# One decoder layer on one core: where the two halves of eight modulation products stand among the attention groups

**Trace summary.** The page is one execution under the profiler, slowest core; times in us unless marked ns, Lnnn a source line. Parts: engine busy times, 40 slices in busy tenths (PEclk is TensorE's granted clock), DMA queues, the critical chain, the costliest instruction groups (busy, mean ns, idle before and its releaser), DMA issues.

```text
span 758.4 us, 11131 instructions
## 1 busy us (share of the span) xinstructions
PE 733.1 (97%) x4235; PEld 461.4 (61%) x4235; DVE 409.3 (54%) x942; ACT 205.7 (27%) x418; POOL 170.1 (22%) x193
## 2 busy tenths in 40 slices
PE   7999999999999999999999999989999999999986
PEld 5445465688766656887888444656555555555542
DVE  4124399999999999620254225875332222222235
ACT  5012253405467867003000011222111111111112
POOL 2031011050000000056400004553333333333210
PEclk9999999999999999999999999999999999999999
DMA  8973054023156354565232842369999999999988
GB/s 340 421 264 98 0 219 153 22 113 116 61 203 254 149 191 179 183 215 177 71 112 89 345 176 92 141 248 354 420 426 425 424 425 423 426 426 421 424 339 334
DMA packets 29385, 187.72 MB, mean 248 GB/s; under 512 B 7264, under 2 KB 8352, under 8 KB 17936
## 3 DMA queue, kind: packets, MB, share of 16 engines
q1 hardware_dynamic: 18880, 164.98, 54.2%
q0 software_dynamic: 9536, 19.72, 7.8%
q10 hardware_dynamic: 912, 2.26, 0.8%
HBM read 180.89 MB, written 16.13 MB: 260 GB/s over the span
## 4 chain that ended last, share of the span: by engine, by line
PE 78%; DVE 9%; DMA 8%; issue 2%; ACT 1%; SPq 1%; POOL 1%; DVEq 0%; POOLq 0%; ACTq 0%
PE psum L810 24%; PE psum L1301 14%; PE psum L777 12%; PE psum L1315 7%; DMA arena<-in_experts 5%; PE psum L724 3%; PE psum L1294 2%; DMA ring<-in_stream 2%; PE psum L670 2%; DVE arena L2283 1%; DVE arena L2281 1%; DVE arena L2282 1%; PE psum L653 1%; PE psum L1308 1%; PE psum L908 1%
## 5 line engine op out<-in xcount | busy, mean ns | idle before, releaser
L810 PE MATMUL psum<-hT,ring 128*128 128x260 f32 x640 | 143.2, 384 | 2.0 <-DVE sstat L2367 2.0
L810 PEld LDWEIGHTS psum<-hT,ring 128*128 128x128 f32 x640 | 120.7, 190 | 23.8 <-issue 3.6
L1784 ACT ACTIVATE arena<-psum 128x512 f32<-128x512 f32 (+10 forms) x127 | 68.2, 573 | 226.3 <-PE psum L810 71.3
L777 PE MATMUL psum<-ring,hT 128*128 128x512 f32 (+1 forms) x256 | 93.1, 517 | 0.0
L777 PEld LDWEIGHTS psum<-ring,hT 128*128 128x128 f32 x256 | 47.4, 190 | 41.8 <-issue 32.6
L1301 PE MATMUL psum<-ring,arena 128*64 128x256 f32 x608 | 69.0, 379 | 2.0 <-DMA ring<-in_experts 1.2
L1315 PE MATMUL psum<-arena 128*64 128x512 f32 x280 | 67.8, 605 | 0.8 <-issue 0.8
L1716 POOL DMA_INDIRECT expert_rows<-arena,router x34 | 34.4, 1013 | 139.8 <-DVE arena L2783 127.5
L1301 PEld LDWEIGHTS psum<-ring,arena 128*64 128x64 f32 x608 | 43.9, 137 | 31.1 <-issue 10.1
L2776 DVE COPY arena<-psum 128x128 f32<-128x128 f32 x35 | 10.2, 291 | 95.3 <-PE psum L1308 95.2
L2068 ACT ACTIVATE arena<-psum 64x256 f32<-64x256 f32 x35 | 13.3, 380 | 169.4 <-PE psum L1301 169.4
(11 more groups left out here) (398 smaller groups left out, 956.6 us busy)
## 6 DMA issues: line engine op xcount, KB each, us to landing
ring<-in_stream SPq DMA_DIRECT2D x21, 2048.0 KB, 8.9
ring<-in_experts SPq DMA_DIRECT2D x16, 2048.0 KB, 17.9
arena<-in_experts SPq DMA_DIRECT2D x32, 1024.0 KB, 22.4
arena<-in_experts SPq DMA_DIRECT2D x11, 2048.0 KB, 22.5
hT<-in_experts SPq DMA_DIRECT2D x5, 2048.0 KB, 20.3
ring<-expert_rows SPq DMA_DIRECT2D x8, 512.0 KB, 6.7
ring<-in_stream SPq DMA_DIRECT2D x2, 1280.0 KB, 6.4
arena<-in_x_prompt SPq DMA_DIRECT2D x4, 512.0 KB, 5.4
```

The source lines that it names most:

```text
L777: mm = pe.matmul(psum[:, b, 0:width], hT[:, k, t * P:(t + 1) * P], w[:, k, :], start=(k == 0), stop=(k == KD - 1))
L810: mm = pe.matmul(psum[:, b0 + s, 0:HALF], w[:, k, f * P:(f + 1) * P], rhs[:, k, s * HALF:(s + 1) * HALF], start=(first and k == 0), stop=( ...
L1784: ins = act.activation(out, in_, func, scale=scale)
```

**Old kernel.**

| | us |
|---|---|
| median of 3 runs (lowest, highest) | 760.98 (760.39, 765.49) |
| the profiled execution's own time | 760.19 |
| its span in the profile | 758.4 |
| TensorE busy over the span | 733.1 (97%) |
| VectorE busy | 409.3 (54%) |
| ScalarE busy | 205.7 (27%) |
| GpSimd busy | 170.1 (22%) |

**Task.**

```python
mod = jax.nn.silu(c) @ w_ada + b_ada                    # six terms of 1024 columns each
q, k, v, qi, ki, wi, u, vg, gates = jnp.split(h @ w_in, offsets, axis=-1)
gate_attn, gate_gmlp = jnp.split(jax.nn.sigmoid(gates), 2, axis=-1)
...
s = einsum('bqhgd,bqkhd->bqhgk', qg, k_sel) * HEAD_DIM ** -0.5
p = softmax(where(valid, s, -inf))
o = einsum('bqhgk,bqkhd->bqhgd', p, v_sel)
...
x = x + gate1 * ((gate_attn * (attn @ w_proj_attn) + gate_gmlp * (gm @ w_proj_gmlp)) @ w_out)
x = x + gate2 * moe(rms_norm(x) * (1 + scale2) + shift2)
```

**Patch.** In groups of odd number the first half of the modulation product is issued ahead of the gate block and no longer behind it. The second half is issued behind the second tile of turned probabilities (behind the only one where qb is 0), and no longer behind the last; for qb 0 and 1 this is the same place as before. The lists of the other engines are as they were.

```diff
                     banks.filled(mm, ("probsT", g, c))
-                ada_half(4 + g, 6 + (qb + 1) % 2, 1)
+                    if c == min(qb, 1):
+                        ada_half(4 + g, 6 + (qb + 1) % 2, 1)
                 if jp == 0:
                     banks.begin(pe, ("att", qb), 6 + qb % 2)
...
             for g in range(N_GROUPS):
-                gate_block(g + 1)
+                if g % 2 == 0:
+                    gate_block(g + 1)
                 ada_half(4 + g, 6 + (g // 2 + 1) % 2, 0)
+                if g % 2:
+                    gate_block(g + 1)
                 if g + 1 < N_GROUPS:
                     att_scores(g + 1)
                 att_values(g)
```

**Outcome.** Run time went up by 3.6%.

| | before | after |
|---|---|---|
| median of 10 runs, us | 761.42 | 789.65 |
| lowest and highest | 760.39, 766.97 | 785.99, 793.53 |
| span in the profile, us | 758.4 | 788.7 |
| TensorE busy, us | 733.1 | 748.4 |

The kernel became 3.55% slower: ratio 1.0355, 95% interval 1.0322 to 1.0389.

A forecast was written before the change was run, and what follows sets the result against it. TensorE was taken to set the pace between 200 and 303 us. Bank waits of 13.2 us plus bare sigmoids of 2.2, less 1.2 and 1.2 coming back, gave +13 us: 774 us, range 768.5 to 778.

The forecast's parts named there:

- the waits of the halves: Modulation halves ahead of the gate block in groups 1, 3, 5 and 7 wait for their bank: together some 13.2 us.
- those of the scores: In groups 1, 3 and 5 scores directly behind the gate block wait for its sigmoid: 2.2 us.
- what comes back: Gains: VectorE waits of the gate blocks in groups 2 and 4, about 1.2 us, and third-tile bank waits, 1.2 us.
- ScalarE empties that bank only after the exponentials of the odd group, so the half must wait: Odd groups: the shared modulation bank empties late; waits near 2.9 us in group 1, 3.1 us in group 3.
- In group 7 the weights of the last slice land at about the same time: Group 7: weights land about when the bank is emptied; bank distance 2.6 us, about 0.8 us more after the change.
- TensorE runs at one speed: Attention stage: unstated assumption of the sum, which held no term for half rate behind the waits.
- Scores behind the gate block stand bare for 0.75 us in three groups: Groups 1, 3 and 5: the gate block's 0.60 us sigmoid is no longer covered; 3 x 0.75 = 2.2 us with hand-overs.
- The second half hides four waits of 0.31 us: Groups 4 to 7: four matmuls fill the third tile's wait for its bank; gain 1.2 us.
- Behind the stage nothing absorbs a delay: Behind the 200 to 303 us stage TensorE runs without a gap through gate blocks; expert loads start on its marks.

The follow-up runs named there:

- the second half alone: Against the kernel before, only the second halves moved, behind the second tile of turned probabilities; first halves stayed behind the gate block: 762.87 us against 763.89, ratio 0.9989.
- the first half alone: Against the kernel before, only the first halves moved ahead of the gate block in odd groups; second halves stayed behind the last tile: 789.59 us against 763.89, ratio 1.0321.
- the kernel that was changed in group 1 alone: The kernel before, with the first half issued ahead of the gate block in group 1 only: 769.03 us against 764.68, ratio 1.0064.

**Why the prediction was right in its direction and wrong in its size.**

The prediction was 774 us, 13 us more than before; measured was 789.65, 28 us more. The main cause of the slowdown is the first half of the modulation product (four matmuls, 1.06 us). Ahead of the gate block (7.28 us) it must wait for a PSUM bank and for weights that the gate block had covered: 3.0 to 5.8 us in each of four groups, 16.4 us in all. Behind these waits TensorE ran at half its clock, for about 6 us behind the first three and 3 behind the last, which cost another 9.8 us. Term by term, the waits of the halves were forecast at 13.2 us and measured at 16.4, those of the scores at 2.2 and 3.5, what comes back at 2.4 and 3.2, and the half rate at nothing and 9.8.

- *ScalarE empties that bank only after the exponentials of the odd group, so the half must wait.* Right. The waits of groups 1, 3 and 5 were 3.01, 3.55 and 4.06 us (estimated 2.9, 3.1 and 3.8), and the chain of waits runs through the exponentials and the emptying into the half. With all else as changed, but the bank emptied ahead of the exponentials, the waits of groups 1 and 5 went (0.29 us and none left), and the loss fell from 3.55% to 1.99%.
- *In group 7 the weights of the last slice land at about the same time [as the bank comes free].* Wrong in size. The wait there was 5.78 us and not 3.4: the 2 MB load was issued at 304.24 us and landed 8.58 us later, at 312.82, when the bank had been empty since 311.04. The trace of before had it: there the load was issued at 286.30 us and landed 8.4 us later, 4 us after the bank was empty (290.68). And in group 3 the prediction had not counted weights at all: with the bank emptied early, that wait stayed, 3.60 us, for the weights of slice 7, whose place in the ring of three weight buffers is free only when the gate block of group 2 is done. In these two groups the two causes lay on top of each other. With both removed (the bank emptied early, and groups 3 and 7 in the old order) the kernel took 762.58 us, ratio 0.9985 with an interval of 0.9959 to 1.0011 against the kernel before.
- *TensorE runs at one speed.* The prediction did not say this, but the sum assumed it, and it is the step that failed most. The four waits were priced as idle time alone, while the gate blocks behind them took 9.36, 9.14, 9.11 and 7.81 us in place of 7.28 and the modulation halves 1.94 in place of 1.06. With matmuls of no use put into the waits, which stayed as long, the granted clock of the attention stage stayed at 1.00, the gate blocks took 7.28 us and the kernel 779.68 us. The waits alone, scores included and less what came back, made that stage 16.3 us longer, not far from the forecast 13; the half rate was the missing term.
- *Scores behind the gate block stand bare for 0.75 us in three groups.* Right, 0.79 us each. In group 6 a fourth wait of 1.12 us came, which the second half alone brings as well (1.13) and the first half alone does not: moved up, it pushes the later tiles and with them ScalarE's exponentials and sigmoid back.
- *The second half hides four waits of 0.31 us.* The waits went, but a new wait of the scores, 1.13 us in group 6, took most of it back: moved alone, the second half gave 762.87 against 763.89 us, ratio 0.9989 with an interval of 0.9962 to 1.0015.
- *Behind the stage nothing absorbs a delay.* Right: the attention stage became 26.0 us longer in the profile, and all of it reached the end. Another 4.7 us in the profiled execution came from the half rate near the start of the experts. That was not forecast, and whether the changed order brings it on stays open: single executions of the kernel before vary by 9 us too, with their mean clock.

**What to carry to other kernels.**

Before an instruction is moved ahead of a long block, list all that the block covered for it: the bank it writes, the weights it reads, and what the next instruction behind the block needs. Here, in two of the four groups, each of the first two alone would have held it back, so that removing one only uncovered the other. And reckon that a wait of several microseconds on TensorE can cost more than its length: here 16.4 us of waiting brought 9.8 us of slower matmuls behind it. The Trainium skill warns of this on the page "TensorE: Matmul & The Clock Gate", section "HAM oscillation — how this bites in real kernels": waits for data send the clock back to its lower level, time after time; the trace agrees, with 0.50 behind four waits in one launch, three of them for a bank and one for data. Where such a wait can't be avoided, matmuls of no use in the gap can be cheaper than idling: 779.68 in place of 789.65 us here.

**What the runs showed of the hardware.**

The length of a wait did not decide by itself whether the clock falls. Three microseconds of idling (3.01) were followed by the granted clock of 0.50 in the changed kernel, and by 1.00 in an execution of the kernel that was changed in group 1 alone; 3.60 us were followed by 1.00 in the kernel whose bank was emptied early. What else decides was not tried. Single executions of one kernel differ in mean clock and time together: the kernel before took 759.69 us at a mean granted clock of 0.999 and 768.67 at 0.986, and the one changed in group 1 alone 762.64 at 0.999 and 771.98 at 0.988. At the same mean clock of 0.999 the two differ by 2.95 us, one execution of each, near what the rows of waiting give (2.8).
